# Hybrid decoder layer on 8 cores: attention, sums of squares, RG-LRU and second-norm steps in other places beside the FFN

## The edit

- Attention starts at place 22 instead of 17 and ends at 30, so it stands wholly beside down pieces 0 to 16. The additions of squares go from places 9, 16, 16 to 24, 25, 26, their sum on PE from 17 to 30, behind the attention of that place. For the loop's tiles (T > M0) the squares now lie in the buffer of the convolution's input (xe_sb) instead of the gates' and y1's, and the sum goes to bank 4 instead of 6; its matmuls get a wait for an exponential of attention (item 14), the first value matmul of a tile loses a wait, and ACT's copy of the next convolution input waits for the sum.
- RG-LRU and second-norm steps get other pieces, further apart; y stores and x loads come one to four pieces later.
- DVE does `down_evac(T, 0)` at place 27 instead of behind the norms. The four transposes go from down pieces 11 to 14 to pieces 20 and 21, two each.
- In `front`, DVE does `side(4u+3)` ahead of `lru_second(u-1)` instead of behind it.
- SP issues the copies of the two key/value caches behind the first weight loads instead of ahead of them.

```diff
-ATT_AT = 17
+ATT_AT = 22
 ATT_END = ATT_AT + 9
-CONV = (0, 1, 8, 9)
-CAST = (1, 2, 9, 10)
-GATE = (2, 3, 10, 11)
-NEG = (3, 4, 11, 12)
-ROOT = (5, 13)
-SCAN = (6, 7, 14, 15)
-MIXL = (7, 8, 15, 16)
-SQ_ADD = (9, 16, 16)
-SUMS = 17
-LN2_STAT = (2, 2, 3, 4)
-LN2_ROOT = 5
-LN2_MUL = (5, 5, 11, 12)
-LN2_ADD = (10, 10, 13, 13)
-Y_STORE = (13, 14, 16, 17)
-X_LOAD = (16, 17, 19, 20)
+CONV = (1, 3, 10, 12)
+CAST = (2, 4, 11, 13)
+GATE = (3, 5, 12, 14)
+NEG = (4, 6, 13, 15)
+ROOT = (7, 16)
+SCAN = (8, 9, 17, 18)
+MIXL = (9, 10, 18, 19)
+SQ_ADD = (24, 25, 26)
+SUMS = ATT_AT + 8
+LN2_STAT = (2, 4, 5, 6)
+LN2_ROOT = 7
+LN2_MUL = (5, 7, 13, 14)
+LN2_ADD = (11, 11, 14, 16)
+Y_STORE = (15, 15, 18, 20)
+X_LOAD = (18, 19, 21, 21)
...
     def sq_of(T, c):
+        if T > M0:
+            return slot_of(T, c).xc
         return gates[c] if c < 2 and T != SMP else slot_of(T, c).y1
...
-        return ps[5][0:NS, 0:8] if T == SMP else ps[6][:, 0:8]
+        return ps[5][0:NS, 0:8] if T == SMP else ps[6 if T == M0 else 4][:, 0:8]
...
                 pe.wait_ge(*l_v[T, 3, "QA"])
+                if T > M0:
+                    pe.wait_ge(*a_a[T, 14, "EXP"])
...
                 if s:
                     pe.wait_ge(*a_v[n, s - 1, j, "SCL"])
-                elif j == 1 and n > M0:
-                    pe.wait_ge(*l_v[n, "RV"])
...
-            if k == SUMS:
-                sum_sq(n)
             if ATT_AT <= k < ATT_AT + 8:
...
+            if k == SUMS:
+                sum_sq(n)
...
-                    if 11 <= i < 15:
-                        mix_transposes(n, i - 11)
+                    if i >= 20:
+                        mix_transposes(n, 2 * i - 40)
+                        mix_transposes(n, 2 * i - 39)
...
                 ac.wait_ge(*l_a[T - 1, c, "HS"])
+                if T - 1 > M0:
+                    ac.wait_ge(*l_p[T - 1, "SSQ"])
...
-            ve.tensor_tensor(gates[0], gates[0], sq_of(T, c), ALU.add).then_inc(*l_v.tick(T, c, "QA"))
+            ve.tensor_tensor(sq_of(T, 0), sq_of(T, 0), sq_of(T, c), ALU.add).then_inc(*l_v.tick(T, c, "QA"))
...
                 side(4 * u + 2)
+                side(4 * u + 3)
                 if u:
                     lru_second(u - 1)
...
-                side(4 * u + 3)
...
                 for k in range(NF, ATT_END):
                     mix(n, k)
+                    if k == NF + 5:
+                        down_evac(T, 0)
                 norm_var(n)
                 norms(n)
-            for dh in range(2):
-                if is_last(T):
-                    smp_evac(dh)
-                down_evac(T, dh)
+            else:
+                smp_evac(0)
+                down_evac(T, 0)
+                smp_evac(1)
+            down_evac(T, 1)
...
-        sp.dma_start(out=ks[:, 0:124, :], in_=ck[:, 4:128, :]).then_inc(*d_out.tick("ksc"))
-        sp.dma_start(out=vs[:, 0:124, :], in_=cv[:, 4:128, :]).then_inc(*d_out.tick("vsc"))
         sp.wait_ge(*l_p[M0, "SSQ"])
         for f in range(3):
             gu_load(M0, f)
         sp.wait_ge(*a_v[M0, 3, "YN"])
         for i in range(4):
             dn_load(M0, i)
+        sp.dma_start(out=ks[:, 0:124, :], in_=ck[:, 4:128, :]).then_inc(*d_out.tick("ksc"))
+        sp.dma_start(out=vs[:, 0:124, :], in_=cv[:, 4:128, :]).then_inc(*d_out.tick("vsc"))
```

More of the change, by code:

```diff
@@ L413, in sum_sq @@
                 pe.wait_ge(*l_v[T, 3, "QA"])
+                if T > M0:
+                    pe.wait_ge(*a_a[T, 14, "EXP"])
                 for s in range(nsub):
-                    m = pe.matmul(ssq_ps(T)[:, 2 * s:2 * s + 2], gates[0][:, s * nt:(s + 1) * nt], ones_f[:, 0:2], start=True, stop=True)
+                    m = pe.matmul(ssq_ps(T)[:, 2 * s:2 * s + 2], sq_of(T, 0)[:, s * nt:(s + 1) * nt], ones_f[:, 0:2], start=True, stop=True)
             m.then_inc(*l_p.tick(T, "SSQ"))
```

## What the kernel has to compute

```python
z = jnp.einsum('bsd,de->bse', x, w_in) + b_in
xr, gate, q, k, v = jnp.split(z, SPLITS, axis=-1)
xc = causal_conv(x_ext, conv_w, conv_b)              # width 4, x_ext = history + xr
lru_out, lru_last = rg_lru(xc, lru_h0, ...)          # r, i: block-diagonal sigmoids of xc
#   a = exp(-8 r softplus(-lambda)); u = sqrt(1 - a*a) * (i * xc); h_t = a_t h_{t-1} + u_t
y_lru = jax.nn.gelu(gate) * lru_out
y_attn = swa_banded(rope(q), rope(k), v, sinks)
mixed = jnp.concatenate([rms_norm(y_lru, g_lru), rms_norm(y_attn, g_attn)], axis=-1)
h1 = layer_norm(ALPHA * x + mixed @ w_out + b_out, ln1_g, ln1_b)
hid = jax.nn.silu(h1 @ w_gate) * (h1 @ w_up)
h2 = layer_norm(ALPHA * h1 + hid @ w_down, ln2_g, ln2_b)
```

## The kernel as it stood

| what | value |
| --- | --- |
| time of the three runs | 1882.0, 1887.5 and 2045.4 us, median 1887.5 |
| profiled execution | 1887.4 us; span 1885.8 us on its slowest core (all: 1871.3 to 1885.8) |
| busy share of the span | PE 85% (1605.4 us), DVE 69% (1298.2), ACT 42% (784.5), POOL 6% (118.8) |
| chain that ended last | PE 49%, DVE 24%, issue 17%, ACT 5%, DMA 4% |

### One profiled run, no edit

The page is one execution under the profiler, slowest core; times in us unless marked ns, Lnnn a source line. Parts: engine busy times, 40 slices in busy tenths (PEclk is TensorE's granted clock), DMA queues, the critical chain, the costliest instruction groups (busy, mean ns, idle before and its releaser), DMA issues.

```text
span 1885.8 us, 27600 instructions; the slowest of 8 cores (1871.3 to 1885.8 us)
## 1 busy us (share of the span) xinstructions
PE 1605.4 (85%) x8282; PEld 727.8 (39%) x8282; DVE 1298.2 (69%) x2394; ACT 784.5 (42%) x1408; POOL 118.8 (6%) x82
## 2 busy tenths in 40 slices
PE   5666876589899889988998899889988998896994
PEld 2322332244344334433443344334433443343531
DVE  2684788587748974897489748874896489745525
ACT  3786786636315421542154215431643164313100
POOL 2200002000200010002000100020001000100000
PEclk9787897799999989999999899999999999997997
DMA  9999972714451545154415451545154415432532
GB/s 167 147 135 120 121 101 76 98 53 139 152 139 34 162 155 136 34 168 151 133 40 170 146 130 41 167 150 128 46 172 145 123 46 170 146 104 63 180 91 82
DMA packets 92983, 224.50 MB, mean 119 GB/s; under 512 B 16708, under 2 KB 36292, under 8 KB 92104
## 3 DMA queue, kind: packets, MB, share of 16 engines
q1 hardware_dynamic: 63272, 180.82, 30.4%
q0 software_dynamic: 29568, 41.93, 17.9%
HBM read 246.88 MB, written 37.10 MB: 151 GB/s over the span
## 4 chain that ended last, share of the span: by engine, by line
PE 49%; DVE 24%; issue 17%; ACT 5%; DMA 4%; DVEq 1%; ACTq 0%; POOL 0%; POOLq 0%
PE ps L717 16%; PE ps L679 6%; PE ps L383 5%; PE ps L735 5%; PE ps L694 5%; DVE lt L1138 4%; DVE hs_sb L1138 3%; PE ps L392 3%; DVE bnst L1449 3%; DVE lt L1184 3%; DMA xh<-xpreT 2%; PE ps L424 2%; DVE xh L1138 2%; DVE lt L1196 1%; PE ps L616 1%
## 5 line engine op out<-in xcount | busy, mean ns | idle before, releaser
L679 PE MATMUL ps<-h1T,wgu 128*128 128x512 bf16 x1408 | 356.2, 395 | 48.2 <-DVE hs_sb L1138 46.8
L694 PE MATMUL ps<-h1T,wgu 128*128 128x512 bf16 x1408 | 342.5, 383 | 0.0
L717 PE MATMUL ps<-wdn,hidT 128*128 128x512 bf16 x1408 | 318.0, 379 | 2.0 <-DVE hidT L1138 2.0
L679 PEld LDWEIGHTS ps<-h1T,wgu 128*128 128x128 bf16 x1408 | 133.6, 100 | 230.5 <-issue 103.6
L694 PEld LDWEIGHTS ps<-h1T,wgu 128*128 128x128 bf16 x1408 | 139.9, 99 | 171.1 <-issue 13.4
L717 PEld LDWEIGHTS ps<-wdn,hidT 128*128 128x128 bf16 x1408 | 131.9, 98 | 161.5 <-issue 17.1
L1027 ACT ACTIVATE hs_sb<-ps 128x512 f32<-128x512 f32 x176 | 104.2, 592 | 194.3 <-PE ps L679 126.6
L1138 DVE SCALAR_TENSOR_TENSOR xh<-xh,st,vrow_sb 128x1024 f32<-128x1024 f32 (+1 forms) x132 | 168.8, 1283 | 7.5 <-DVE st L1471 0.5
L1138 DVE SCALAR_TENSOR_TENSOR hs_sb<-hs_sb,ps 128x512 f32<-128x512 f32 x176 | 120.2, 683 | 65.5 <-ACT hs_sb L1027 49.3
L1138 DVE SCALAR_TENSOR_TENSOR xh<-xh,ps 128x512 f32<-128x512 f32 (+1 forms) x66 | 41.0, 682 | 171.2 <-PE ps L717 122.7
L1138 DVE SCALAR_TENSOR_TENSOR hidT<-hs_sb,ps 128x512 bf16<-128x512 f32 x176 | 121.0, 688 | 38.2 <-DVE hs_sb L1138 22.8
(11 more groups left out here) (234 smaller groups left out, 2103.3 us busy)
## 6 DMA issues: line engine op xcount, KB each, us to landing
wgu<-wgu_b SPq DMA_DIRECT2D x176, 512.0 KB, 3.9
wdn<-wdn_b SPq DMA_DIRECT2D x176, 256.0 KB, 2.8
xh<-xmain SPq DMA_DIRECT2D x32, 512.0 KB, 5.1
yp<-xh SPq DMA_DIRECT2D x32, 512.0 KB, 5.3
wgu_b<-w_gu POOLq DMA_DIRECT2D x6, 1536.0 KB, 54.5
xh<-xpreT POOLq DMA_DIRECT2D x8, 1024.0 KB, 39.2
hidT<-xmainT POOLq DMA_DIRECT2D x8, 1024.0 KB, 10.2
vrow_sb<-vrow SPq DMA_DIRECT2D x1, 3204.0 KB, 26.2
```

The lines of the kernel that those rows point to most:

```text
L679: m = pe.matmul(bG[:, :], wgu[:, sl, 0, k, :], h1T[:, k, :], start=k == 0, stop=k == 7)
L694: m = pe.matmul(bU[:, :], wgu[:, sl, 1, k, :], h1T[:, k, :], start=k == 0, stop=k == 7)
L717: m = pe.matmul(ps[s][:, :], hidT[:, f, s * 128:(s + 1) * 128], wdn[:, i % 4, f2, :], start=f == 0, stop=f == NF - 1)
```

## On the chip

The edit saved 3.4% of the run time.

The changed kernel took 1820.2 us (median of four runs) against 1886.5: a ratio of 0.9657, 95% interval 0.9643 to 0.9671. One run of each kernel fell in a slow state (2022.2 and 2045.4 us) and is left out of the ratio. Forecast were 1816 us, with 1783 to 1848 as the range. The profiled execution spans 66.5 us less than that of before; lines have moved by 2 to 8, so L681 is L679 before and L719 is L717.

What follows compares the result with a forecast made beforehand. DVE was taken to bound gate/up while idling in down. Six tiles × (−16.5 + 7.05) = −56.7, first tile −6.6 and front −8 made −71 us: 1887.4 to 1816 us, range 1783 to 1848.

Steps and rivals of the forecast that it cites:

- DVE sets gate/up's pace: Gate/up, six loop tiles: DVE's summed steps set the time, 89.0 us instead of 105.5, −16.5 us each.
- 3.5 us for collisions: Gate/up: POOL's residual additions collide twice with the scans of pieces 17 and 18; bounds 0 and 4 × 1.77 us.
- rival 2: All four POOL additions hold up scans or masks, 25 us more: 1841 us; chance 0.09.
- A table switch without a drain: ScalarE's square roots in gate/up: a table load costs 1.28 us, with no drain of about 1380 ns behind it.
- rival 5: Longer table switches hold ScalarE back, two of some 1.4 us more a tile: 1835 us; chance 0.02.
- Down pays for attention: Seven down stages: attention steps 4.45, ones-matmuls 1.0 and evacuation wait 1.6 us add 7.05 us a tile.
- rival 3: Down's normalization chain shows, PE standing at piece 20, at worst 52 us in all: 1868 us; chance 0.08.
- Front: DVE's side steps ahead of two scans shorten PE's waits before the first gate/up stage: −8 us, bounds 0 and 13.
- rival 6: The front's order does nothing: 1824 us, within the forecast; no chance of its own given.
- I keep 2.5 of 9.4: Front, PE's wait of 9.38 us for masks at 289.50 us: 2.5 us of it were to remain.
- Rival 4: Gate/up is held by its weight stream at 137 GB/s and stays at 105.5 us: 1929 us; chance 0.04.
- Rival 1: No collision with the scans and no wait for roots, 4.5 us less a tile: 1785 us; chance 0.13.

Runs made afterwards that it cites:

- the x loads' run: Against the changed kernel, only the x loads move, from places 18, 19, 21, 21 to 21, 21, 21, 21: 1799.8 us.
- old tables: Changed kernel with the tables of RG-LRU, second norm, y stores and x loads at their old numbers, packed into pieces 0 to 16: 1861.9 us.
- scans beside down: Changed kernel with a tile's last two scan steps moved from pieces 17 and 18 to places 22 and 23, beside down: 1800.2 us.

## Afterwards

### Why the prediction held, and where its steps missed

**DVE sets gate/up's pace.** Held. In tile 3 DVE had no gap over 0.25 us until 1021 us, and the checkpoints came out: after piece 14's silu 64.0 us into the stage by forecast, 63.6 measured; the stage 89.0 and 88.3 (88.8 at the median). Two errors inside cancel, which is luck. The forecast's wait of 1 us for the roots at piece 16 did not occur: ACT was done with them at 1004.4, 4 us before the multiply that needs them. And the end took longer: from the end of silu 18 at 1020.7 to the down stage 7.3 us passed, not 6.1, since PE, released by silu 18's first step only, had most of the gate matmuls of piece 20 still to do.

```profile
1020.01 1.89 PE L681 MATMUL ps<-h1T,wgu 128*128 128x512 bf16 x8 [2.04 <-DVE hs_sb L1143]
```

On this core stages took up to 90.3; in tile 4's, 90.1, a late scan took 3.05 us and a product 2.65 beside POOL. The forecast's 3.5 us for collisions measured 3.2 a stage by the x loads' run, so rival 2 (all four additions hold DVE up) falls: in tile 3 the last two met only silu. In the first stage it measured 4.5, one reason why that came out at 86.2 us (median) and not 83; another is PE's further work there, 79.8 − 22 × 3.45 = 3.9 us by its window where the forecast took some 2.

**A table switch without a drain.** Held by the row: in the changed kernel the root at piece 16 starts 0.02 us behind its load, and the tanh 0.01 behind the load back.

```profile
1001.69 1.28 ACT L872 ACT_TABLE_LOAD   x1
1002.99 0.63 ACT L872 ACTIVATE lt<-lt 128x512 f32<-128x512 f32 x1
...
1004.69 1.28 ACT L1032 ACT_TABLE_LOAD   x1 [0.24 <-PE ps L681]
1005.98 0.60 ACT L1032 ACTIVATE hs_sb<-ps 128x512 f32<-128x512 f32 x1
```

The drain of about 1380 ns a switch that the Trainium skill states (ScalarE: Activation LUTs, What ACT_TABLE_LOAD costs) does not appear in these records, and the measurement decides: rival 5 falls.

**Down pays for attention.** Held: +6.9 us a tile at the median against 7.05. The five added steps cost what the trace of before gave; the ones-matmuls, 1.0 forecast, stand 0.89 us ahead of the next down matmul:

```profile
1063.78 1.03 PE L419 MATMUL ps<-ones_f,xe_sb 128*128 128x2 f32 x8
1064.67 7.07 PE L719 MATMUL ps<-wdn,hidT 128*128 128x512 bf16 x32
```

The wait for the evacuation, 1.6 forecast, measured 1.04. The normalization chain shows nowhere: the transposes at pieces 20 and 21 start without a wait, so rival 3 falls.

**Front.** The direction held and 8 us lies in what undoing it showed (3 to 8 at the start itself, 7 to 12 without waits for transfers), so rival 6 falls. One step did not hold: "I keep 2.5 of 9.4" at the second wait. Its place is taken by 4.86 us of waiting for the exponential and 5.4 for a division at 293.3 us; the sign asked for under half of 9.4. So this wait gave back little, and the gain must come from others; which ones is not shown. That the sum came near 8 is luck in this part.

**Weights.** Rival 4 falls: the gate/up stage took in 163 GB/s, above the 147 from which it decides.

**Rival 1** (no collisions and no wait for roots, 1785) was too far: without collisions the kernel takes 1799.8, as there was no wait for roots to win back.

### What to carry to other kernels

Where one engine is crowded in one stage and idle in the next, add up its instructions by stage: a sum from start to start, with the place where the other engine takes over, gave the repeated stages' times within 1% here, with two errors of about 1 us that cancelled. The same kind of sum missed by 4.8 us where the other engine took over a piece earlier than reckoned (old tables), and by 2.2 where the crowded engine no longer set the pace to the end (scans beside down). Ask of every place not only how much room there is but what holds the instruction up there: moving the four x loads gained 20 us a run where it took POOL's additions away from two-input VectorE work, and with the scans beside down it lost some 40 (1830.8 against 1791.2 us) because it brought them together. If the same steps stay in a stage, spread them to its end: packing them cost 5.4 us a stage here.
